# Feed-forward products of a transformer kernel by a seven-product scheme on 2x2 quarters

### What does this kernel compute?

```python
def swiglu(h, w_in, w_out):
    g, u = jnp.split(h @ w_in, 2, axis=-1)
    return (jax.nn.silu(g) * u) @ w_out
...
x = x + 0.5 * swiglu(rmsnorm(x, norm_ffn1[l]), w_ffn1_in[l], w_ffn1_out[l])
...
x = x + merged @ w_out[l]
x = x + 0.5 * swiglu(rmsnorm(x, norm_ffn2[l]), w_ffn2_in[l], w_ffn2_out[l])
```

### What does the change do?

Each feed-forward product is computed by the Strassen-Winograd scheme: the operands are cut into 2x2 quarters, and seven products of sums of quarters replace the eight of plain quarters. `up` runs for all 11 steps first, with step `s` in four banks and step `s+1` in the other four; a step has 7 products, each of two blocks and four 128x128 weight tiles with 128 moving tokens. Then `down` runs for all 11 steps, into seven banks. VectorE forms the sums of weights (some in place in the ring slot) and of tokens, and puts the products together. The order of the stream, the place of the load of the attention bias (now once per layer, since its memory is used by the sums) and the clearing of banks ahead of a feed-forward follow from it. The diff below shows TensorE (`up`, `down`), then VectorE (from `weights_up` on), then ScalarE (from the copy of the first product on); `tt` is `tensor_tensor`. At the end GpSimd, not shown, adds `ffU[0]` and `ffU[1]` to the second half of the tokens.

```diff
-            for s in range(FF_STEPS + 1):
-                if s < FF_STEPS:
-                    order += [(f"ffi{l}{f}", 256 * s, "columns"), (f"ffi{l}{f}", D_FF + 256 * s, "columns")]
-                if s > 0:
-                    order += [(f"ffo{l}{f}", 256 * (s - 1), "rows")]
+            for s in range(FF_STEPS):
+                order += [(f"ffi{l}{f}", 256 * s, "columns"), (f"ffi{l}{f}", D_FF + 256 * s, "columns")]
+            order += [(f"ffo{l}{f}", 256 * s, "rows") for s in range(FF_STEPS)]
...
-                if sums:
-                    for b in range(4, 8):
-                        clear(bank[b])
...
+                def up(s):
+                    engine.wait_ge(*pe.at("ff_read", c + s - 1))
+                    ws = [take()[:, :].rearrange("p (j i k c) -> p i j k c", j=2, i=2, k=4) for _ in range(2)]
+                    x = lambda i, j: lambda k: hT[:, 4 * j + k, NC + 128 * i:NC + 128 * i + 128]
+                    y = lambda i: lambda k: ffS[i][:, k, :]
+                    plain = lambda i, j: lambda p, k: ws[p][:, i, j, k, :]
+                    summed = lambda i: lambda p, k: ffT[s % 2][p][i][:, k, :]
+                    products = ((x(0, 0), plain(0, 0)), (x(0, 1), plain(1, 0)), (x(1, 1), summed(2)), (y(1), summed(1)),
+                                (y(0), summed(0)), (y(2), plain(0, 1)), (y(3), plain(1, 1)))
+                    for t, (a_, w) in enumerate(products):
+                        o = bank[4 * (1 - s % 2) + t // 2]
+                        if t == 2:
+                            engine.wait_ge(*pe.at("ff_weights", c + s + 1))
+                        if t == 3 and s == 0:
+                            engine.wait_ge(*pe.at("ff_features", n + 1))
+                        for p in range(2):
+                            at = 256 * (t % 2) + 128 * p
+                            for k in range(4):
...
+                                mm(o[:, at:at + 128], w(p, k), a_(k), start=k == 0, stop=k == 3,
+                                   ev="ff_products" if end else None, frees=2 if end and t == 6 else 0)
+
+                def down(s):
+                    engine.wait_ge(*pe.at("ff_rows", c + s + 1))
+                    w = take()[:, :].rearrange("p (i j c) -> p i j c", i=2, j=2)
+                    h, a_, d = ffH[:, s], ffA[s % 2], ffD[s % 2]
+                    products = ((h[:, 0, :], w[:, 0, 0]), (h[:, 1, :], w[:, 1, 0]), (a_[1], d[1]), (a_[0], d[0]),
+                                (a_[3], w[:, 1, 1]), (a_[2], w[:, 0, 1]), (h[:, 3, :], d[2]))
+                    for t, (lhsT, rhs) in enumerate(products):
+                        if s == 0 and t in (0, 4):
+                            engine.wait_ge(*pe.at("ff_read", c + FF_STEPS - 1 + t // 4))
+                        mm(bank[t][:, :], lhsT, rhs, start=s == 0, stop=s == FF_STEPS - 1,
+                           ev="ff_out" if s == FF_STEPS - 1 else "ff_down" if t == 6 else None, frees=t == 6)
+
+                for s in range(FF_STEPS):
                     up(s)
+                for s in range(FF_STEPS):
+                    down(s)
...
+            def weights_up(n, s):
...
+                if s >= 2:
+                    engine.wait_ge(*v.at("ff_products", 4 * (FF_STEPS * n + s - 1)))
+                T = ffT[s % 2]
+                for p in range(2):
+                    tt(T[p][0], ws[p][:, 0, 1], ws[p][:, 0, 0], ALU.subtract).then_inc(*v.inc())
+                first = v.last()
+                for p in range(2):
+                    tt(ws[p][:, 0, 1], ws[p][:, 1, 1], ws[p][:, 0, 1], ALU.subtract).then_inc(*v.inc())
+                engine.wait_ge(*first)
+                for p in range(2):
+                    tt(T[p][1], ws[p][:, 1, 1], T[p][0], ALU.subtract).then_inc(*v.inc())
+                engine.wait_ge(*v.last())
+                for p in range(2):
+                    tt(T[p][2], ws[p][:, 1, 0], T[p][1], ALU.subtract).then_inc(*v.inc("ff_weights" if p else None))
+
+            def weights_down(n, s):
...
+                if s < 2:
+                    engine.wait_ge(*v.at("ff_products", 4 * (FF_STEPS * n + FF_STEPS - 1)))
+                else:
+                    engine.wait_ge(*v.at("ff_down", (FF_STEPS - 1) * n + s - 1))
+                tt(T[0], w[:, 0, 1], w[:, 0, 0], ALU.subtract).then_inc(*v.inc())
+                tt(S[0], h[:, 2, :], h[:, 3, :], ALU.add).then_inc(*v.inc())
+                first = v.last()
+                tt(w[:, 0, 1], w[:, 1, 1], w[:, 0, 1], ALU.subtract).then_inc(*v.inc())
+                engine.wait_ge(*first)
+                tt(T[1], w[:, 1, 1], T[0], ALU.subtract).then_inc(*v.inc())
+                tt(S[1], S[0], h[:, 0, :], ALU.subtract).then_inc(*v.inc())
+                second = v.last()
+                tt(S[2], h[:, 0, :], h[:, 2, :], ALU.subtract).then_inc(*v.inc())
+                engine.wait_ge(*second)
+                tt(T[2], w[:, 1, 0], T[1], ALU.subtract).then_inc(*v.inc())
+                tt(S[3], h[:, 1, :], S[1], ALU.subtract).then_inc(*v.inc("ff_rows"))
...
+                def hidden(s):
+                    engine.wait_ge(*v.at("ff_silu", c + s + 1))
+                    C = ffC[s % 2]
+                    stt(ffH[:, s], C[:, 0], 0.5, C[:, 1], ALU.mult, ALU.mult).then_inc(*v.inc("ff_hid"))
...
+                def quarters(s):
+                    C = ffC[s % 2]
+                    q = lambda i, j: C[:, :, 2 * i + j, :]
+                    P_ = [bank[4 * (1 - s % 2) + t // 2][:, 256 * (t % 2):256 * (t % 2) + 256].rearrange("p (a b) -> p a b", a=2)
+                          for t in range(7)]
+
+                    engine.wait_ge(*v.at("ff_first", c + n + s + 1))
+                    tt(q(0, 0), ffP[s % 2], P_[1], ALU.add).then_inc(*v.inc())
+                    engine.wait_ge(*v.at("ff_products", 4 * (c + s) + 2))
+                    tt(q(1, 0), ffP[s % 2], P_[3], ALU.add).then_inc(*v.inc())
+                    engine.wait_ge(*v.last())
+                    engine.wait_ge(*v.at("ff_products", 4 * (c + s) + 3))
+                    tt(q(0, 1), q(1, 0), P_[4], ALU.add).then_inc(*v.inc())
+                    u4 = v.last()
+                    tt(q(1, 0), q(1, 0), P_[5], ALU.add).then_inc(*v.inc())
+                    u3 = v.last()
+                    engine.wait_ge(*u4)
+                    tt(q(1, 1), q(0, 1), P_[5], ALU.add).then_inc(*v.inc())
+                    engine.wait_ge(*u3)
+                    tt(q(1, 0), q(1, 0), P_[2], ALU.add).then_inc(*v.inc())
+                    engine.wait_ge(*v.at("ff_products", 4 * (c + s) + 4))
+                    tt(q(0, 1), q(0, 1), P_[6], ALU.add).then_inc(*v.inc("ff_read"))
...
+                for s in range(FF_STEPS):
+                    if s < FF_STEPS - 1:
+                        weights_up(n, s + 1)
+                    else:
+                        weights_down(n, 0)
+                    if s > 0:
+                        hidden(s - 1)
+                    quarters(s)
+                weights_down(n, 1)
+                hidden(FF_STEPS - 1)
+                for s in range(2, FF_STEPS):
+                    weights_down(n, s)
...
+                o = 7 * n
+                x = lambda i, j: xt[:, i, 512 * j:512 * j + 512]
+                engine.wait_ge(*v.at("ff_first", (FF_STEPS + 1) * (n + 1)))
+                tt(x(0, 0), x(0, 0), ffU[0], ALU.add).then_inc(*v.inc())
+                x00 = v.last()
+                engine.wait_ge(*v.at("ff_out", o + 2))
+                engine.wait_ge(*x00)
+                tt(x(0, 0), x(0, 0), bank[1][:, :], ALU.add).then_inc(*v.inc())
+                engine.wait_ge(*v.at("ff_out", o + 3))
+                tt(ffU[0], ffU[0], bank[2][:, :], ALU.add).then_inc(*v.inc("ff_u2"))
+                engine.wait_ge(*v.last("ff_u2"))
+                engine.wait_ge(*v.at("ff_out", o + 4))
+                tt(ffU[1], ffU[0], bank[3][:, :], ALU.add).then_inc(*v.inc("ff_u4"))
+                engine.wait_ge(*v.last("ff_u4"))
+                tt(x(0, 1), x(0, 1), ffU[1], ALU.add).then_inc(*v.inc())
+                engine.wait_ge(*v.last())
+                engine.wait_ge(*v.at("ff_out", o + 5))
+                tt(x(0, 1), x(0, 1), bank[4][:, :], ALU.add).then_inc(*v.inc("x_new"))
+                engine.wait_ge(*v.at("ff_out", o + 6))
+                engine.wait_ge(*v.at("ff_joined", 2 * n + 1))
+                tt(x(1, 0), x(1, 0), bank[5][:, :], ALU.add).then_inc(*v.inc())
+                x10 = v.last()
+                engine.wait_ge(*v.at("ff_joined", 2 * n + 2))
+                tt(x(1, 1), x(1, 1), bank[5][:, :], ALU.add).then_inc(*v.inc())
+                engine.wait_ge(*v.at("ff_out", o + 7))
+                engine.wait_ge(*x10)
+                tt(x(1, 0), x(1, 0), bank[6][:, :], ALU.add).then_inc(*v.inc("x_new"))
...
             def mixer(l):
...
+                weights_up(2 * l + 1, 0)
...
+                    act(ffP[s % 2], bank[4 * (1 - s % 2)][:, 0:256].rearrange("p (a b) -> p a b", a=2), ACT.Copy, "ff_first")
+                    if s > 0:
```

(113 more changed lines are left out.)

### What did one profiled run look like?

One profiled execution on the slowest core, in us unless ns is written; L12 is line 12 of the kernel. 1 busy time (PEld: TensorE's weight loads), 2 busy tenths in 40 slices (PEclk: granted clock), 3 DMA queues, 4 the chain that ended last, 5 costly groups with the idle time before them and its releaser, 6 DMA issues.

```text
span 2869.7 us, 32630 instructions
## 1 busy us (share of the span) xinstructions
PE 2650.3 (92%) x13248; PEld 1934.1 (67%) x13256; DVE 607.0 (21%) x1277; ACT 564.6 (20%) x984; POOL 103.6 (4%) x90
## 2 busy tenths in 40 slices
PE   5999889897899999989998799999999997899998
PEld 2686588786556555567776487677677684686775
DVE  1554446302211111010003711000100108211000
ACT  3623422211211111110012611100100115211000
POOL 0000244200000000000000000000000000000000
PEclk8999999999999999989998899999999999899999
DMA  6226100044799999944432024344344330034430
GB/s 272 73 111 243 45 16 1 1 176 175 297 422 422 422 422 422 422 161 150 150 143 88 1 88 190 133 148 160 132 148 160 132 131 16 22 155 176 149 129 15
DMA packets 71170, 481.86 MB, mean 168 GB/s; under 512 B 7840, under 2 KB 11424, under 8 KB 13600
## 3 DMA queue, kind: packets, MB, share of 16 engines
q1 hardware_dynamic: 65808, 472.46, 42.1%
q10 hardware_dynamic: 5264, 8.00, 0.8%
HBM read 476.23 MB, written 4.19 MB: 167 GB/s over the span
## 4 chain that ended last, share of the span: by engine, by line
PE 84%; DVE 6%; DMA 5%; ACT 3%; issue 2%; SPq 0%; ACTq 0%; DVEq 0%; POOL 0%; POOLq 0%
PE bank L490 82%; DMA ring<-in_stream 4%; ACT arena L1880 2%; PE bank L502 2%; DVE arena L1179 1%; DVE softmax_small L1758 1%; DVE arena L1756 1%; DVE arena L1779 0%; ACT hT L1880 0%; DMA bias_scratch<-arena 0%; ACT ring_late L1880 0%; DVE arena L1437 0%; ACT L1880 0%; DVE arena L1473 0%; DVE softmax_small L1766 0%
## 5 line engine op out<-in xcount | busy, mean ns | idle before, releaser
L490 PE MATMUL bank<-hT,ring 128*128 128x256 f32 (+1 forms) x2880 | 694.1, 400 | 8.1 <-issue 6.7
L490 PEld LDWEIGHTS bank<-hT,ring 128*128 128x128 f32 x2880 | 549.4, 191 | 143.3 <-issue 74.2
L1880 ACT ACTIVATE arena<-bank 128x512 f32<-128x512 f32 (+2 forms) x424 | 241.9, 570 | 1688.8 <-PE bank L490 1663.4
L490 PE MATMUL bank<-hT,ring_late 128*128 128x256 f32 x2240 | 496.1, 381 | 6.7 <-issue 6.7
L490 PEld LDWEIGHTS bank<-hT,ring_late 128*128 128x128 f32 x2240 | 428.5, 191 | 74.3 <-issue 16.1
L490 PE MATMUL bank<-arena 128*128 128x128 f32 (+4 forms) x2368 | 409.0, 332 | 67.8 <-ACT arena L1880 43.5
L490 PE MATMUL bank<-ring,arena 128*64 128x256 f32 (+3 forms) x2432 | 405.2, 426 | 31.3 <-DMA ring<-in_stream 29.0
L490 PEld LDWEIGHTS bank<-arena 128*128 128x128 f32 (+2 forms) x2368 | 306.5, 196 | 155.1 <-issue 66.7
L490 PEld LDWEIGHTS bank<-ring,arena 128*64 128x64 f32 (+2 forms) x2432 | 223.8, 146 | 196.7 <-issue 134.0
L1179 DVE TENSOR_TENSOR arena<-arena,bank 128x512 f32<-128x512 f32 x60 | 41.2, 687 | 1135.1 <-PE bank L490 1076.5
L490 PE MATMUL bank<-ring_late,arena 128*64 128x256 f32 (+2 forms) x960 | 235.7, 459 | 3.2 <-DVE arena L1501 2.3
(11 more groups left out here) (170 smaller groups left out, 1137.3 us busy)
## 6 DMA issues: line engine op xcount, KB each, us to landing
ring<-in_stream SPq DMA_DIRECT2D x248, 1024.0 KB, 8.6
ring_late<-in_stream SPq DMA_DIRECT2D x198, 1024.0 KB, 10.5
bias_scratch<-arena ACTq DMA_DIRECT2D x12, 256.0 KB, 2.0
arena<-bias_scratch ACTq DMA_DIRECT2D x2, 1536.0 KB, 9.8
constants<-in_con SPq DMA_DIRECT2D x1, 1184.0 KB, 9.3
x_tok<-in_x SPq DMA_DIRECT2D x1, 1024.0 KB, 5.1
arena<-in_ctx SPq DMA_DIRECT2D x1, 1024.0 KB, 6.8
out<-x_tok SPq DMA_DIRECT2D x2, 512.0 KB, 2.7
```

The source lines that it names most:

```text
L490: ins = engine.matmul(out_, lhsT, rhs, start=start, stop=stop, skip_group_check=True)
L1880: engine.activation(o, i, f, **kw).then_inc(*s_.inc(ev))
```

### How long did it take before?

| what | value |
|---|---|
| time, median of 3 runs | 2869.3 us (2868.37 to 2870.67) |
| the profiled execution | 2871.55 us, span 2869.7 us |
| PE (TensorE matmul) busy | 2650.3 us, 92% of the span |
| PEld (weight load) busy | 1934.1 us, 67% |
| DVE (VectorE) busy | 607.0 us, 21% |
| ACT (ScalarE) busy | 564.6 us, 20% |
| mean granted TensorE clock | 0.965 |
| chain that ended last | PE 84%, DVE 6%, DMA 5%, ACT 3% |
| DMA | 481.86 MB, mean 168 GB/s |

### What happened to the run time?

Run time went down by 3.2%.

The changed kernel takes 2775.74 us (median of 4 runs, 2773.98 to 2780.66) against 2869.1 us before: 0.9677 of the time, 95% interval 0.966 to 0.9693, or 93.4 us less.

The account below looks back on a forecast made before the run. The prediction took the feed-forwards to be bound by TensorE: 38 us from down plus 36 us from up, minus 12 us, gives 62 us less, 2807 us. The range runs from 108 to 122.5 ns for the 128-column matmul.

Parts of the forecast that it names:

- the 108 to 122.5 ns from which the range was taken: Up, price of a 128-column matmul: 108 ns saves 76 us in all, 122.5 ns saves 4 us.
- down saves 0.86 us a step: Down: seven products of 512 columns, 14 records for 16, saving 0.86 us a step, 38 us in all.
- up saves 0.83 us a step: Up: 112 records of 128 columns at 116 ns take 13.0 us a step, saving 36 us in all.
- 12 us for the ends, the turns and the starts of the feed-forwards: Feed-forward edges: 6 us for end chains of nine additions, 6 us for waits at up-to-down turns and starts.
- The way to a slower kernel, 2935 us: Feed-forwards: VectorE's dependent sums outgrow the matmuls, up 15 us a step, down 6.9 us; about 2935 us, no chance given.
- the moved load of the bias costs nothing: Attention bias load: moved, it lies beside the projections and costs nothing.

### Why was the prediction right, and which term was too small?

The forecast was 2807 us, 62 us less than before, and the measured time is 2775.7 us, 93.4 us less. The mechanism was right and two terms of the sum were off, both to the same side, so they do not cancel. The 111.7 ns that a narrow record costs lie inside the 108 to 122.5 ns from which the range was taken.

The kernel is faster because TensorE, which has no slack in the feed-forwards, streams fewer columns: 112 records of 128 columns at 111.7 ns for 64 of 256 at 216 ns in every step of up, and 14 of 512 for 16 in every step of down. Adding an eighth product back to up cost 79.9 us (16 * 44 records at 111.7 ns are 78.6 us), to down 39.0 us (2 * 44 at 429 ns are 37.8 us).

- The forecast that the feed-forwards are bound by TensorE, and that down saves 0.86 us a step, 38 us in all, was right: a step takes 6.01 us for 6.86 us, and one product put back costs 39.0 us.
- The forecast that up saves 0.83 us a step, 36 us in all, at 116 ns for a record of 128 columns, is the term that was mis-sized. A step saves 1.31 us, 58 us in all, since a record costs 111.7 ns. With the 256-column matmuls of the kernel before split in two and nothing else changed, a record takes 111.6 ns as well, so it is the price of the form, not of the scheme. The difference of 4.3 ns is 44 * 112 * 4.3 ns = 21 us of the 31 us by which the forecast was too high. The 116 ns, and the 122.5 ns at the other end of the range, were read from a stretch of the delta rule, as the distance between the starts of two matmul rows divided by the records in it. The weight loads of that stretch, one for each record, show what else lay there (timeline of the kernel before, all engines; PEld is the weight load):

```profile
...
453.14 2.65 PEld L490 LDWEIGHTS bank<-arena 128*128 128x128 f32 x23 [0.24 <-issue]
...
456.07 0.97 PEld L490 LDWEIGHTS bank<-arena 128*128 128x128 f32 x8 [0.28 <-issue]
...
457.97 2.75 PEld L490 LDWEIGHTS bank<-arena 128*128 128x128 f32 x24
...
460.65 0.97 PEld L490 LDWEIGHTS bank<-constants,arena 128*128 128x128 f32 x8
...
```

  The loads of the 32 records, which were taken for 122.5 ns each, stop for 0.28 us before the last eight; 32 records at 111.7 ns would be 3.57 us of the 3.92 us, so most of the excess is this break. The loads of the 24 records, taken for 116 ns, run from 457.97 to 460.65, 111.7 ns each. The 0.10 us more between the matmul rows lie at the start: the first matmul begins 0.01 us behind its load, at 457.98, and the next row 0.11 us behind its load, at 460.76. So the narrow record cost about 111.7 ns there too, and the forecast took a break and a start for a price.
- The forecast took off 12 us for the ends, the turns and the starts of the feed-forwards. These cancel. In the changed kernel (timeline, all engines; the last down, and the first row behind it):

```profile
...
1436.43 0.69 DVE L1796 TENSOR_TENSOR x_tok<-x_tok,arena 128x512 f32<-128x512 f32 x1 [4.18 <-ACT arena L2010]
...
1438.59 2.94 POOL L2001 TENSOR_TENSOR x_tok<-x_tok,arena 128x512 f32<-128x512 f32 x2 [892.79 <-DVE arena L1802]
1439.27 1.14 DVE L1807 TENSOR_TENSOR x_tok<-x_tok,arena 128x512 f32<-128x512 f32 x1
...
1439.83 1.02 PE L501 MATMUL bank<-arena 128*128 128x512 f32 x2
...
1441.05 0.68 DVE L1813 TENSOR_TENSOR x_tok<-x_tok,bank 128x512 f32<-128x512 f32 x1
...
1442.24 0.68 DVE L1819 TENSOR_TENSOR x_tok<-x_tok,bank 128x512 f32<-128x512 f32 x1
...
1445.93 3.31 PE L513 MATMUL bank<-constants,arena 128*128 128x128 f32 x16 [5.08 <-ACT arena L2010]
...
```

  TensorE stands idle for 5.08 us behind the first feed-forward, and in the kernel before for 4.03 us (its timelines, start and end of that feed-forward):

```profile
...
1233.71 3.65 PE L502 MATMUL bank<-constants,arena 128*128 128x128 f32 x16 [12.54 <-ACT arena L1880]
...
1237.15 1.28 PE L490 MATMUL bank<-zero 128*128 128x512 bf16 x4
1238.27 13.98 PE L490 MATMUL bank<-hT,ring_late 128*128 128x256 f32 x64
...
1469.94 3.51 PE L502 MATMUL bank<-constants,arena 128*128 128x128 f32 x16 [4.03 <-ACT arena L1880]
...
```

  The chain of additions costs 1.05 us there (1.41 and 0.74 us behind the second and the third), where 1.5 us were allowed. Clearing four banks ahead of a feed-forward, which the change drops, had taken 1.12 us (1237.15 to 1238.27), and that is won back. At the turn from up to down the first records of down start 3.58 us behind the last 32 of up, at the usual distance, so it costs nothing. The allowance of 12 us was nearly all too much, and with the 21 us above it makes up the miss.
- The way to a slower kernel, 2935 us, was that VectorE's sums, each waiting for the one before, outgrow the matmuls. They do not. VectorE is busy for 88.8 of 136 us in up and 34.5 of 60 us in down. In a step of up it is busy for 8.2 us (the step from 1249.53 to 1262.04) where the forecast had 9.5 us, in one of down 3.3 us (1380.61 to 1386.62) where it had 4.2 us: the eight weight sums start about 0.61 us apart though a record is 0.69 us long, since one begins before the last has ended, and take 5.0 us. With these sums cut to a sixteenth of their elements the kernel took 2777.8 us, as the changed kernel did, so TensorE neither waits for them nor is slowed by them.
- The forecast that the moved load of the bias costs nothing was right: from the transposes behind the first feed-forward to those behind the mixer it is 342.7 us, 343.4 us before.

What is left open: why the weight loads on the delta-rule stretch stop for 0.28 us, for which the profile names no other engine.

### What carries over to other kernels?

Here TensorE ran without gaps and VectorE stood by (21% busy), and an eighth of the multiplications could be bought with additions, for a gain of 2.16 us of 20.7 us a step. Before counting on it, price the narrower matmul from a stretch that runs without a break, for which the rows of the weight loads are worth a look, and count the additions by the distance between their starts: here the narrow form took back 19 us of the 114 us that an eighth of the feed-forwards' 44 steps of 20.7 us would be. Here the operands' sums were made one step ahead and neighbouring steps of up wrote to different banks, and the additions did not show; a kernel without either was not run.

### What did the runs show of the hardware?

Below 128 columns a record hardly gets cheaper. The router's matmuls, in the changed kernel, have 36 columns and 128x128 weights (timeline of PE):

```profile
...
705.35 3.66 PE L501 MATMUL bank<-w_router,hT 128*128 128x36 f32 x32
708.85 1.53 PE L501 MATMUL bank<-arena,rel_bias 128*128 128x512 f32 x3
```

32 records in 3.50 us are 109 ns each, for 36 columns, at a granted clock of 1.00 (2.4 GHz); 128 columns cost 111.7 ns. So a matmul of 256 columns can be halved for 3% more time (223 ns for 216 ns), but a further halving with as many weights would save nearly nothing by this row; that was not run. That it is the weight load that sets these 109 ns fits, but no run varied the weights alone. The Trainium skill ("TensorE: Matmul & The Clock Gate", section "LDWEIGHTS (loading the stationary operand)") puts a weight load at its columns over 1.2, which gives 107 ns for 128 as an estimate; the row at 109 ns agrees.

At the end of the feed-forward VectorE's addition L1807, with both inputs in SBUF, took 1.14 us while GpSimd was adding too (1438.59 to 1441.53); the same form took 0.69 us at L1796, ahead of GpSimd's, and an addition with one input in PSUM beside GpSimd 0.68 us (L1813). The Trainium skill ("SBUF — State Buffer", section "SBUF: two separate sides") has VectorE operations with two inputs in SBUF contend with GpSimd operations that read SBUF; this trace agrees. At all four feed-forwards L1807 took 1.14 us and L1796 0.69 us. The addition is 0.45 us longer each time; that the kernel loses as much by it is not shown.
